# Projection and compressed attention in one stage: key products between the softmax tiles, one exponential per tile, causal bias on TensorE

### What does this kernel compute?

```python
def nsa_mixer(x, w_in, cmp_pe, cmp_w1, cmp_w2, w_out):
    proj = x @ w_in
    q, kc, vc, ks, vs, kw, vw, gl = jnp.split(proj, NSA_SPLITS, axis=-1)
    ...
    kcmp = compress_blocks(kc, cmp_pe[0], cmp_w1[0], cmp_w2[0])   # gelu MLP over blocks of 32 tokens, stride 16
    vcmp = compress_blocks(vc, cmp_pe[1], cmp_w1[1], cmp_w2[1])
    cmp_mask = cmp_end[None, :] <= t[:, None]
    s_cmp = jnp.einsum('btghd,bngd->bghtn', q, kcmp) * scale
    p_cmp = masked_softmax(s_cmp, cmp_mask)
    o_cmp = jnp.einsum('bghtn,bngd->btghd', p_cmp.astype(vcmp.dtype), vcmp)
    imp = jnp.einsum('bghtn,nj->bgtj', p_cmp, cmp_to_slc_weights(n_cmp, n_slc))
    ...
    _, sel = lax.top_k(score, n_sel)          # 8 of 16 blocks of 64 tokens, for each token and group
    ...                                       # selected and sliding-window attention, gates, w_out
```

### What was edited?

The two stages become one. Twelve feature-major tiles are made first, then values and gates; the four key tiles, with weight buffers of their own, follow later, each behind the scores of two tiles. The compressor's weights are asked for when the twelfth tile is done, and its input is laid out so that the 63 columns of one matmul are adjacent. The causal bias is added in PSUM by a bf16 matmul with the identity. VectorE takes the maximum from PSUM and subtracts it for all heads at once, ScalarE makes one exponential of the whole tile, and VectorE sums it. The choice of blocks is made once for four tiles. The ring of tiles has three buffers instead of four. In the attention stage ScalarE waits for the stores of the probabilities; in the gMLP stage the second gate product stands ahead of the bias.

```diff
--- before.py
+++ after.py
@@ -1379,13 +1379,13 @@
                                         self.w_spT[:, n, :], start=True, stop=True)
             last.then_inc(self.mix_done, 1)
+        gate(1)
         pe.wait_ge(self.rows_loaded, 32)
         pe.wait_ge(self.sums_kept, 1)
         for g in range(KE):
             last = nc.tensor.matmul(banks[:, 4 + g // 4, (g % 4) * P:(g % 4 + 1) * P], self.left[:, g * P:(g + 1) * P],
                                     self.right[:, g * P:(g + 1) * P], start=True, stop=True)
         last.then_inc(self.spread, 1)
-        gate(1)
         pe.wait_ge(self.bias_kept, 1)
         for n in range(KE):
             mix(n)
@@ -1649,7 +1649,7 @@
     def __init__(self, chip):
         self.qT = chip.at("qT", FT_AT, [P, HEADS // 2, T])
...
-        self.cmp_in = chip.at("cmp_in", FT_AT + 32, [P, 2, GROUPS, T // 2])
+        self.cmp_in = chip.at("cmp_in", FT_AT + 32, [P, 2, GROUPS, CMP_STRIDE // 2, 2 * T // CMP_STRIDE // 2])
...
-def nsa_projection_stage(nc, chip, ctx, nsa, w_fm, w_tok):
...
+class Projection:
...
+    FIRST_TILES, Q_TILES = FM_TILES - 4, HEADS * DH // P
...
+        raw_at, hi_at = (116, 132), (124, 188)
...
+        self.key_raw = [chip.at(f"proj_key_raw{c}", at, [P, KD, P]) for c, at in enumerate((141.5, 132))]
+        self.key_hi = [chip.at(f"proj_key_hi{c}", 176 + 8 * c, [P, KD, P], F32R) for c in range(2)]
+        self.key_lo = [chip.at(f"proj_key_lo{c}", 180 + 8 * c, [P, KD, P], F32R) for c in range(2)]
...
+    def load_key(self, sp, n):
+        if n == 1:
+            sp.wait_ge(self.value_done, 2 * NT)
+        if n >= 2:
+            sp.wait_ge(self.key_w_ready, n - 1)
+        sp.dma_start(self.key_raw[n % 2][:], self.w_fm[self.FIRST_TILES + n].rearrange("p (k c) -> p k c", k=KD)
+                     ).then_inc(self.key_loaded[n % 2], 16)
+    def sync(self, sp):
+        for p in range(2):
+            first = KD * KVW * p
+            sp.dma_start(self.value_raw[p][:], self.w_tok[:, first:first + KD * self.WIDTHS[p]].rearrange("p (k n) -> p k n", k=KD)
+                         ).then_inc(self.value_loaded[p], 16)
+        self.load_key(sp, 0)
+        for n in range(2, self.FIRST_TILES):
+            sp.wait_ge(self.w_ready, n - 1)
+            sp.dma_start(self.raw[n % 2][:], self.w_fm[n].rearrange("p (k c) -> p k c", k=KD)).then_inc(self.loaded[n % 2], 16)
...
+        which, c = divmod(n - self.Q_TILES, 2)
+        for g in range(2):
+            for parity in range(2):
+                source = pair(banks[64 * g:64 * g + 64, first:first + 2, :])[:, parity::2]
+                last = nc.scalar.activation(nsa.cmp_in[64 * parity:64 * parity + 64, which, 2 * c + g].rearrange("p r n -> p n r"),
+                                            source.rearrange("p (n r) -> p n r", r=CMP_STRIDE // 2), ACT.Copy)
+        last.then_inc(self.kept, 1)
...
+    def split_key(self, act, n):
+        act.wait_ge(self.key_loaded[n % 2], 16 * (n // 2 + 1))
+        if n >= 2:
+            act.wait_ge(self.key_done, n - 1)
+        self.nc.scalar.activation(self.key_hi[n % 2][:], self.key_raw[n % 2][:], ACT.Copy).then_inc(self.key_w_hi, 1)
+    def keep_key(self, act, n):
+        act.wait_ge(self.key_done, n + 1)
+        which, c = divmod(n, 2)
+        first = 4 + 2 * c
+        if n == 2:
+            act.wait_ge(self.key_w_ready, 4)
+        for g in range(2):
+            for rows in range(2):
+                last = self.nc.scalar.activation(self.nsa.kT[64 * rows:64 * rows + 64, which, 2 * c + g, :],
+                                                 pair(self.chip.banks[64 * g:64 * g + 64, first:first + 2, :]), ACT.Copy)
+        last.then_inc(self.key_kept, 1)
+    def scalar(self, act):
+        self.split(act, 0)
+        self.split(act, 1)
+        for n in range(self.FIRST_TILES):
+            self.keep(act, n)
+            if n + 2 < self.FIRST_TILES:
+                self.split(act, n + 2)
+            if n == self.Q_TILES - 1:
+                self.split_values(act, 0)
+                self.split_values(act, 1)
+        self.split_key(act, 0)
         for p in range(2):
             for t in range(NT):
...
+    def low_key(self, pool, n):
+        pool.wait_ge(self.key_w_hi, n + 1)
+        if n >= 2:
+            pool.wait_ge(self.key_done, n - 1)
+        self.nc.gpsimd.tensor_tensor(self.key_lo[n % 2][:], self.key_raw[n % 2][:], self.key_hi[n % 2][:].bitcast(F32),
+                                     ALU.subtract).then_inc(self.key_w_ready, 1)
+    def gpsimd(self, pool, masks):
+        for n in range(self.FIRST_TILES):
+            pool.wait_ge(self.w_hi_done, n + 1)
+            self.nc.gpsimd.tensor_tensor(self.w_lo[n % 2][:], self.raw[n % 2][:], self.w_hi[n % 2][:].bitcast(F32),
+                                         ALU.subtract).then_inc(self.w_ready, 1)
+            if n == self.Q_TILES + 1:
+                self.low_values(pool, 0)
+                masks()
+                self.low_values(pool, 1)
+        self.low_key(pool, 0)
+    def key_product(self, pe, n):
+        pe.wait_ge(self.key_w_ready, n + 1)
+        if n >= 2:
+            pe.wait_ge(self.key_kept, n - 1)
+        feature_major_product(self.nc, self.chip, 4 + 2 * (n % 2), self.key_hi[n % 2], self.key_lo[n % 2]).then_inc(self.key_done, 1)
+    def tensor(self, pe):
+        nc, chip = self.nc, self.chip
+        for n in range(self.FIRST_TILES):
+            pe.wait_ge(self.w_ready, n + 1)
+            if n >= 2:
+                pe.wait_ge(self.kept, n - 1)
+            feature_major_product(nc, chip, 2 * (n % 2), self.w_hi[n % 2], self.w_lo[n % 2]).then_inc(self.product_done, 1)
+        hT_hi, hT_lo = chip.hT
         for p in range(2):
...
+    w1 = chip.at("cmp_w1", 164, [P, 2, PAIRS, DH])
...
+    e = [chip.at(f"cmp_e{b}", FT_AT + 32 + 4 * b, [P, HEADS, 64]) for b in range(RING)]
...
+    pg = [chip.at(f"cmp_pg{b}", 192 + 4 * b, [P, HEADS, 64]) for b in range(2)]
+    open_bias = chip.at("cmp_open_bias", 200, [P, NT, 64], BF16)
...
+    kc = chip.at("cmp_k", 202, [P, GROUPS, 2, 64])
...
     banks = chip.banks
...
+        proj.sync(sp)
+        sp.wait_ge(proj.product_done, proj.FIRST_TILES)
+        for j, done in enumerate((k_loaded, v_loaded)):
+            sp.dma_start(w1[:, j], cmp_w1[j]).then_inc(done, 16)
+        for n in range(1, 4):
+            proj.load_key(sp, n)
...
+        proj.gpsimd(pool, masks)
+        pool.wait_ge(hidden_done, 2)
+        nc.gpsimd.memset(nsa.onehot[:], 0.0).then_inc(onehot_filled, 1)
+        pool.wait_ge(onehot_filled, 1)
         nc.gpsimd.affine_select(
             out=nsa.onehot[:].rearrange("r g (j k) -> r g j k", k=SLC_LEN),
             in_=nsa.onehot[:].rearrange("r g (j k) -> r g j k", k=SLC_LEN), compare_op=ALU.not_equal, fill=1.0,
-            base=0, pattern=[[-NSLC, GROUPS], [-1, NSLC], [0, SLC_LEN]], channel_multiplier=1).then_inc(mask_made, 1)
-        pool.wait_ge(mask_made, 6)
-        nc.gpsimd.memset(forced[:, :, 0:1], FORCE).then_inc(mask_made, 1)
+            base=0, pattern=[[-NSLC, GROUPS], [-1, NSLC], [0, SLC_LEN]], channel_multiplier=1).then_inc(onehot_made, 1)
...
     @block.tensor
     def _(pe):
...
+        proj.tensor(pe)
+        def hidden_layer(j, lo, hi):
+            bank = 6 * j
+            for l in range(lo, hi):
+                nc.tensor.matmul(banks[0:DH, bank, 0:GROUPS * NCMP].rearrange("p (g n) -> p g n", g=GROUPS), w1[:, j, l, :],
+                                 nsa.cmp_in[:, j, :, l % STEP, l // STEP:l // STEP + NCMP], start=(l == 0), stop=(l == PAIRS - 1))
+                last = nc.tensor.matmul(banks[0:DH, bank + 1, 0:1], w1[:, j, l, :], pe_in[:, j, l:l + 1],
                                         start=(l == 0), stop=(l == PAIRS - 1))
-            last.then_inc(hidden_done, 1)
+            if hi == PAIRS:
+                last.then_inc(hidden_done, 1)
+        def scores(s):
+            b, t = s % 2, ORDER[s]
+            if s >= 2:
+                pe.wait_ge(shifted, s - 1)
+            if s == 0:
+                pe.wait_ge(kc_ready, 2)
+            for j in range(HEADS // 2):
+                nc.tensor.matmul(banks[:, 2 * b + j // 4, P * (j % 4):P * (j % 4 + 1)],
+                                        nsa.qT[:, j, t * P:(t + 1) * P], kc[:, j // 2].rearrange("p a n -> p (a n)"),
+                                        start=True, stop=False)
+                last = nc.tensor.matmul(banks[:, 2 * b + j // 4, P * (j % 4):P * (j % 4 + 1)], chip.ident_bf[:],
+                                        open_bias[:, t:t + 1, :].broadcast_to([P, 2, 64]), start=False, stop=True)
+            last.then_inc(scored, 1)
+        pe.wait_ge(k_loaded, 48)
+        pe.wait_ge(proj.value_kept, 2 * NT)
+        hidden_layer(0, 0, PAIRS)
+        pe.wait_ge(v_loaded, 16)
+        hidden_layer(1, 0, PAIRS // 2)
         pe.wait_ge(hidden, 1)
-        nc.tensor.matmul(banks[0:DH, 4, 0:GROUPS * NCMP], w2[:, 0, :], hid[0][:].rearrange("p g n -> p (g n)"),
```

(177 more changed lines are left out.)

141 lines of the change are left out of this document (71 added, 70 removed).

### What does the profiler show before the change?

One profiled execution on the slowest core, in us unless ns is written; L12 is line 12 of the kernel. 1 busy time (PEld: TensorE's weight loads), 2 busy tenths in 40 slices (PEclk: granted clock), 3 DMA queues, 4 the chain that ended last, 5 costly groups with the idle time before them and its releaser, 6 DMA issues. The chain is left out here.

```text
span 3074.1 us, 36453 instructions
## 1 busy us (share of the span) xinstructions
PE 2844.3 (93%) x13446; PEld 2271.5 (74%) x13446; DVE 1511.3 (49%) x1886; ACT 1374.6 (45%) x2334; POOL 1282.7 (42%) x776
## 2 busy tenths in 40 slices
PE   6999399999898899999999889999999899999998
PEld 5886366666666678888787767788777788887887
DVE  2000687787876645555556411311466555555544
ACT  3231677676765544444334332311244444443332
POOL 1221544443434376666344231011344666663533
PEclk8999699999999899999999989999999999999999
DMA  3110200000003322222455321333554122223553
GB/s 116 48 37 15 60 8 10 8 9 8 10 5 131 130 76 83 83 83 83 153 167 179 110 82 41 138 124 124 192 174 154 56 82 83 83 83 130 175 178 127
DMA packets 122951, 279.33 MB, mean 91 GB/s; under 512 B 41954, under 2 KB 58658, under 8 KB 115746
## 3 DMA queue, kind: packets, MB, share of 16 engines
q1 hardware_dynamic: 122788, 277.18, 26.3%
HBM read 216.39 MB, written 60.75 MB: 90 GB/s over the span
## 5 line engine op out<-in xcount | busy, mean ns | idle before, releaser
L663 POOL TENSOR_TENSOR ffn_down_w_lo<-ffn_down_raw_w,ffn_down_w_hi 128x1024 fp32r<-128x1024 f32 x88 | 214.4, 2441 | 295.0 <-ACT ffn_down_w_hi L530 294.7
L1189 PE MATMUL banks<-seven,up_z_hi 128*128 128x512 f32 x1056 | 326.6, 390 | 10.6 <-ACT up_h_v L997 8.6
L702 DVE TENSOR_TENSOR ffn_down_p_lo<-ffn_down_raw_p,ffn_down_p_hi 128x512 fp32r<-128x512 f32 x88 | 208.2, 2374 | 194.7 <-ACT ffn_down_p_hi L535 194.6
L1189 PEld LDWEIGHTS banks<-seven,up_z_hi 128*128 128x128 f32 x1056 | 197.3, 188 | 56.0 <-ACT up_h_v L997 12.8
L1189 PE MATMUL banks<-seven,up_x_hi 128*128 128x512 f32 x704 | 222.0, 397 | 13.5 <-DVE seven L737 10.5
L2314 DVE TENSOR_TENSOR att_pT_lo<-banks,att_pT_hi 128x512 fp32r<-128x512 f32 (+1 forms) x296 | 202.1, 689 | 65.0 <-ACT att_pT_hi L2231 50.4
L829 PE MATMUL banks<-ffn_down_w_hi,ffn_down_p_hi 128*128 128x512 f32 x704 | 219.7, 393 | 14.3 <-DVE ffn_down_p_lo L702 10.9
L2231 ACT ACTIVATE att_pT_hi<-banks 128x512 fp32r<-128x512 f32 (+1 forms) x296 | 175.7, 596 | 115.4 <-PE banks L2394 113.9
L829 PE MATMUL banks<-ffn_down_w_lo,ffn_down_p_hi 128*128 128x512 f32 x704 | 218.7, 392 | 0.0
L829 PE MATMUL banks<-ffn_down_w_hi,ffn_down_p_lo 128*128 128x512 f32 x704 | 217.8, 391 | 0.0
L1189 PE MATMUL banks<-seven,up_y_hi 128*128 128x512 f32 x704 | 216.9, 389 | 0.6 <-DVE seven L758 0.6
(11 more groups left out here) (322 smaller groups left out, 6955.3 us busy)
## 6 DMA issues: line engine op xcount, KB each, us to landing
up_raw<-in_ffn_w_up SPq DMA_DIRECT2D x44, 1024.0 KB, 4.8
ffn_down_raw_w<-in_ffn_w_down SPq DMA_DIRECT2D x88, 512.0 KB, 3.5
gated<-up_cg SPq DMA_DIRECT2D x44, 512.0 KB, 2.6
ffn_down_raw_p<-gated SPq DMA_DIRECT2D x88, 256.0 KB, 3.7
sg_down_raw_w<-in_sg_w_out SPq DMA_DIRECT2D x32, 512.0 KB, 3.6
out_raw_w<-in_nsa_w_out SPq DMA_DIRECT2D x16, 512.0 KB, 3.5
ffn_down_x<-x_mid SPq DMA_DIRECT2D x16, 512.0 KB, 4.1
v_raw<-in_sg_w_v SPq DMA_DIRECT2D x16, 512.0 KB, 3.5
```

The source lines that it names most:

```text
L663: self.nc.gpsimd.tensor_tensor(self.w_lo[s][:], self.raw_w[j % 2][:], self.w_hi[s][:].bitcast(F32), ALU.subtract).then_inc(self.w_lo_done, 1)
L702: self.nc.vector.tensor_tensor(lo[:], self.p_raw(j), hi[:].bitcast(F32), ALU.subtract).then_inc(self.p_lo_done, 1)
L1189: last = nc.tensor.matmul(self.bank(n, bank), a[:, k, :], self.seven.factor(product, part, k), start=(first and k == 0 and x == 0), stop=( ...
```

### How long did it take before?

| what | value |
|---|---|
| time, median of 3 runs | 3075.75 us (3073.33 to 3077.5) |
| the profiled execution | 3075.76 us, span 3074.1 us |
| mean granted clock of TensorE | 0.967 |
| PE busy | 2844.3 us (93%) |
| DVE, ACT, POOL busy | 1511.3, 1374.6, 1282.7 us |

### What was predicted before the run?

Before, latency bound the kernel here, not TensorE: one chain of scores to choice. Ending the stage near 315 instead of 368.7 us gives 54, plus 3 clock, plus 2 gMLP, less 7 waits: 52 us, so 3024 us, between 3011 and 3041.

### Faster or slower?

The edit saved 1.8% of the run time.

| | before | after |
|---|---|---|
| median | 3075.95 us (4 runs) | 3020.89 us (3017.47 to 3023.76, 4 runs) |
| ratio | 1 | 0.9821, 95% interval 0.9804 to 0.9838 |
| profiled execution, span | 3075.76 us, 3074.1 us | 3023.76 us, 3022.0 us |
| mean granted clock of TensorE | 0.967 | 0.975 |
| PE, DVE, ACT, POOL busy | 2844.3, 1511.3, 1374.6, 1282.7 us | 2832.4, 1515.5, 1346.8, 1281.0 us |

The change takes 55.1 us off. PE's busy time fell by only 11.9 us, so most of the gain is idle time of TensorE that is gone. The profiled execution was the slowest of its four; its span is 52.1 us shorter than that of the profiled execution before.

A forecast was written before the change was run, and what follows sets the result against it.

The forecast's parts named there:

- 54 less 7 for waits: Compressed stage: its end moves from 368.7 to near 315 us, 54 us, with 7 us taken off for waits between interleaved engines.
- the 5 us added for the clock and for gMLP: After the compressed stage: 3 us for attention starting at a clock above 0.50, 2 us for part of a gMLP wait.
- the whole stretch from 265.5 to 368.7 us: Kernel before: engines follow one chain of scores, maximum, exponentials and choice; TensorE waits 33.0 us for the choice alone.
- The values were to end at 221 us: TensorE's path: values end near 221 us, then hidden layer 19, scores 21, keys 43.5, some 4 of waits, about 309.
- The saving by reading adjacent columns: Hidden layer: 64 pairs go from 0.50 us each to about 0.3 us with adjacent columns, so 19 us.
- VectorE, GpSimd and ScalarE need less than this: Merged stage: these three engines need less time than TensorE's path, which ends at about 309 us.
- The stage was to end with the last key tile's copy, at 315: Merged stage's tail: keeping the last key tile (4.1 us) and the last of the choice end it near 315 us.
- The 7 us set aside for waits between the interleaved engines: Merged stage: 7 us taken off the gain for waits between the interleaved engines.
- The 3 us for attention starting at a higher clock: Attention's start: 3 us gained by starting at a granted clock higher than 0.50.
- The 2 us in gMLP: gMLP stage: 2 us gained for part of TensorE's 4.8 us wait.
- sixteen exponentials became one: Merged stage's softmax: given as the reason that VectorE, GpSimd and ScalarE need less time than TensorE; no separate size.
- The case for slower: Merged stage: every key product waits for the softmax around it; stage about 375 us, kernel about 3083 us; slower 0.02.

### Why was the prediction right, and where a step of it was off?

The prediction was 3024 us, between 3011 and 3041; measured were 3020.9. That the total came so close is in part luck: 47 us were forecast up to attention's start (54 less 7 for waits) and 52.1 measured, and of the 5 us added for the clock and for gMLP only part came. The main cause of the 55 us, about half of them, is the one it named: four key products of 10.9 us each were moved into time in which TensorE waited for the softmax and the choice of blocks. With only these products put back ahead of the compressor, the kernel took 3048.3 us, 27.4 more; from the hidden layer's end to the stage's end it then took 61.6 us and not 78.2, so of the products' 43.5 us 26.9 are hidden and 16.6 are not. With sixteen exponentials a tile in both kernels, the same move was worth 24.7 us.

The rest is made up of smaller parts, most of them measured. The adjacent columns of the compressor's input: with the old layout alone the kernel took 3037.0 us, 16.2 more. The compressor's weights loaded during the values: 6.2 us of their stretch (3.8 us of wait, then matmuls at half the granted clock). The gate product of gMLP ahead of the bias: 4.3 us up to the stage's first product, 3.4 up to its last. These two are read from stretches of the trace; with both put back the total rose by only 7.0 us. With keys, exponentials, layout and gate all put back, the kernel took 3063.1 us: 42.3 above the changed kernel, and 14.3 below the kernel before in the same comparison. The load during the values stayed in that kernel and accounts for 6.2 of the 14.3; the other 8 (the barrier, the bias on TensorE, one choice for four tiles, exponentials without a bias operand) were not told apart.

Point by point:

- The prediction called the whole stretch from 265.5 to 368.7 us in the kernel before bound by latency. That holds from about 310 us on, where TensorE idled. Before that the hidden layer kept TensorE busy for 32.6 us (all of the window from 275 to 300 us), and there the gain is of another kind: faster reads, 16.2 us, which the prediction had in its sum.
- The values were to end at 221 us, and the hidden layer, the scores and the keys to follow on one path of TensorE: it held. Values ended near 220, the hidden layer took 18 us (to 238.2), a round of two score tiles and one product took 16.2 us (10.9 + 2 x 2.7), and TensorE waited 0.7 us for another engine until it ended near 304, predicted 309. The saving by reading adjacent columns was priced from a matmul of 128 columns (0.21 us for 252) and came out small: with the old layout alone the kernel took 16.2 us more, where that arithmetic gave 13 (32 - 19). Read with a step of 32 bytes, the hidden layer's 64 large matmuls took 32.5 us; read from adjacent columns, 17.5. The Trainium skill, "SBUF — State Buffer", section "Specifications (TRN2)", says that SBUF has 16-byte lines and needs at least two hits per line for full bandwidth. The trace agrees: with a step of 32 bytes every value lies in a line of its own, and that is the slow case.
- "VectorE, GpSimd and ScalarE need less than this": true for the sum (behind the hidden layer the eight tiles and the choice took 61.6 us with the keys moved away, and TensorE's path with the keys 65.8, 238.2 to 304) and false for the tail, and this is the step that failed. The stage was to end with the last key tile's copy, at 315; it ended at 316.4, by another chain. VectorE made the choice for four tiles in one piece (10 us, 290.4 to 300.4) ahead of the last two tiles; the exponentials, the last copy of keys and GpSimd's last three tiles all queued behind it, and TensorE idled 17.0 us at the border. This is read from the order of the rows; no run moved or split the choice, so what that would give is open. The 7 us set aside for waits between the interleaved engines did not arise in the rounds. The stage's end was near the forecast by luck: TensorE was 5 us earlier and the tail 6 us longer.
- The 3 us for attention starting at a higher clock did not come: this term was wrong. In the 17.0 us idle the granted clock fell to 0.50, the lower of its two levels (1.2 GHz), and was back at full speed only at about 335 us, some 17 us into the stage; in the kernel before it was back some 10 us into it. Attention began 52.1 us earlier, and its last low part of probabilities came 52.7 us earlier, so the stage as a whole took 0.6 us less in spite of the clock; from what, no run shows.
- The 2 us in gMLP: right in kind, 4.3 in size at the first product and 3.4 at the last. The wait of 4.8 us for the bias rows went; instead TensorE waited 2.4 us for the bias itself. The low clock moved with it: before the first product the granted clock was 0.50 for 7 us and 0.75 for 11 us in the kernel before, and 0.75 for 4 us and 0.50 for 7 us in the changed one, where it was still 0.91 in the 7 us behind.
- That sixteen exponentials became one was given as a reason that the other engines keep up. It was not needed: with sixteen again the kernel took 3019.9 us. They cost ScalarE 3.8 us a tile, within TensorE's 8.1, and their sums come with them, while the single one leaves VectorE a sum of 1.2 us a tile.
- The case for slower (each product waits for the softmax around it, 3083 us) needed waits of TensorE inside the rounds of two score tiles and one product; there were none.

### What carries over to other kernels?

Look for work that a latency-bound chain does not need and that stands ahead of it; moved inside, it is hidden only up to the time that its engine idles there, here 27 of 43.5 us. Once that engine never waits, as here in every round, further work on it costs about its own time: the old layout's 15 us more of matmuls cost 16.2 us. Price the tail by itself: an engine that does one long piece (here the choice, 10 us) ahead of short urgent ones can decide the stage's end, even where its sum of work is small. And do not add an instruction's busy time to that of its accumulator read: take the distance between starts.

### What did the runs show of the hardware that was not expected?

An exponential of 128x63 with a bias operand for each partition took 0.33 us (0.33 from start to start), one with a constant scale and no such operand 0.24 us; both kept an accumulator. Besides that operand the two instructions differ only in the scale, a constant in the second. The Trainium skill, "ScalarE: Activation LUTs", section "What ACT_TABLE_LOAD costs", says that each such pointer operand adds about 93 ns. The trace agrees (334 against 241 ns, means over 128 instructions each).

The step on the writing side cost too: ScalarE's 16 copies into the adjacent layout took 17.4 us, those into the old one 9.5 us. They were off the path, beside TensorE's 10.9 us a tile.
